# Order of the score and mask products, and the place of the halo's column sums, in a streaming encoder layer

### What does this kernel compute?

```python
def stick_breaking_block(q, k, v, q_pos, k_pos):
    z = jnp.einsum('bhqd,bhkd->bhqk', q, k).astype(jnp.float32) * (SB_DH ** -0.5)
    valid = k_pos[None, :] < q_pos[:, None]
    log_fail = jnp.where(valid, jax.nn.log_sigmoid(-z), 0.0)
    after = lax.cumsum(log_fail, axis=3, reverse=True) - log_fail
    a = jnp.where(valid, jnp.exp(jax.nn.log_sigmoid(z) + after), 0.0)
    return jnp.einsum('bhqk,bhkd->bhqd', a, v.astype(jnp.float32)).astype(v.dtype)
```

### Which lines change?

The two score products of a masked item are issued one after the other, and the two mask products behind them. The halo's rounds have six steps in place of five: VectorE's additions stay in steps 1 to 3, the sums into PSUM and the exp move to step 4, the products with the values and the copies to step 5. A round's gaps are 1.0, 1.0, 1.0, 1.0, 1.0 and 0.8 (sum 5.8) in place of 1.2, 0.8, 0.8, 1.2 and 0.8 (sum 4.8). The other new names hold the values that stood there.

```diff
-            yield 2, tok
+            yield TAIL, tok
+
+    FIRST, TAIL, SG = 4, 2, 0.8
+    HALO_GAPS = (1.0, 1.0, 1.0, 1.0, 1.0, 0.8)
 
     def retention_tokens():
         out = [("own",)]
         for m in range(-2, 8):
-            out += [("smp", m, 0), ("gap", 0.8), ("smp", m, 1), ("gap", 0.8)]
+            out += [("smp", m, 0), ("gap", SG), ("smp", m, 1), ("gap", SG)]
         for r in range(2):
-            for stage in range(5):
-                out += [("hal", r, stage), ("gap", 1.2 if stage in (0, 3) else 0.8)]
+            for stage in range(6):
+                out += [("hal", r, stage), ("gap", HALO_GAPS[stage])]
         return out + [("sb",)] + item_tokens(0, ITEMS_IN_RETENTION)
 
-    FIRST = 4
...
# TensorE, halo_sb
-            elif stage == 3:
+            elif stage == 4:
...
-            elif stage == 4:
+            elif stage == 5:
...
# TensorE, scores
                 ins = pe.matmul(PS[:, b + hp, q0:512], KT[rs, c, blk * 128:(blk + 1) * 128], SQT[rs, c, q0:512],
                                 start=True, stop=False, skip_group_check=True)
-                if it["mask"] is not None:
+            if it["mask"] is not None:
+                for hp in range(2):
                     ins = pe.matmul(PS[:, b + hp, q0:q0 + 128], IDENT, it["mask"], start=False, stop=False, skip_group_check=True)
...
# ScalarE, halo_sb
-                elif stage == 3:
+                elif stage == 4:
...
# VectorE, halo_sb
-            else:
+            elif stage == 5:
```

### What did one profiled run look like?

The page is one execution under the profiler, slowest core; times in us unless marked ns, Lnnn a source line. Parts: engine busy times, 40 slices in busy tenths (PEclk is TensorE's granted clock), DMA queues, the critical chain, the costliest instruction groups (busy, mean ns, idle before and its releaser), DMA issues.

```text
span 2350.7 us, 39070 instructions; the slowest of 8 cores (2341.1 to 2350.7 us)
## 1 busy us (share of the span) xinstructions
PE 1839.9 (78%) x10493; PEld 848.4 (36%) x10676; DVE 1338.1 (57%) x2869; ACT 1429.9 (61%) x2296; POOL 223.8 (10%) x238
## 2 busy tenths in 40 slices
PE   5978587688887777779788778888877888857795
PEld 2544243444433333333333333333333333323342
DVE  2323366555764625676758356564745655574786
ACT  1222243256677566687865769897677989823462
POOL 0000010000000000121111001110000211000231
PEclk9999788799986888899998889999889999988897
DMA  8777574122333471636354212111421121241332
GB/s 148 156 153 179 108 124 97 29 49 52 59 60 107 107 145 41 136 97 146 89 131 150 80 57 72 57 71 65 138 87 55 64 79 38 81 161 54 124 128 81
DMA packets 60527, 226.60 MB, mean 96 GB/s; under 512 B 7120, under 2 KB 25120, under 8 KB 44064
## 3 DMA queue, kind: packets, MB, share of 16 engines
q0 software_dynamic: 20720, 100.00, 22.0%
q1 hardware_dynamic: 35248, 122.01, 14.9%
q10 hardware_dynamic: 4352, 2.10, 0.4%
HBM read 240.57 MB, written 51.25 MB: 124 GB/s over the span
## 4 chain that ended last, share of the span: by engine, by line
PE 44%; DVE 18%; issue 15%; ACT 13%; DMA 8%; DVEq 1%; ACTq 1%; POOL 0%; SPq 0%; POOLq 0%
PE PS L871 9%; PE PS L512 8%; PE PS L969 5%; ACT ARENA L1169 4%; PE PS L863 4%; PE PS L830 3%; ACT ARENA L1165 3%; PE PS L814 3%; PE PS L834 2%; PE PS L849 2%; DMA mk_o<-ARENA 2%; DMA ARENA<-w_in 2%; PE PS L524 1%; ACT ARENA L1334 1%; DVE ARENA L1683 1%
## 5 line engine op out<-in xcount | busy, mean ns | idle before, releaser
L871 PE MATMUL PS<-ARENA 128*128 128x512 bf16 (+1 forms) x2044 | 437.3, 365 | 54.7 <-DVE ARENA L1753 30.6
L1165 ACT ACTIVATE ARENA<-PS 128x1024 f32<-128x1024 f32 (+4 forms) x333 | 299.5, 899 | 178.8 <-PE PS L817 106.6
L1263 ACT ACTIVATE ARENA<-PS 128x1024 bf16<-128x1024 f32 (+3 forms) x320 | 287.5, 898 | 75.4 <-PE PS L834 68.4
L1169 ACT ACTIVATE ARENA<-ARENA 128x1024 bf16<-128x1024 f32 (+4 forms) x333 | 310.7, 933 | 1.4
L512 PE MATMUL PS<-ARENA 128*128 128x512 bf16 (+1 forms) x1050 | 263.4, 403 | 50.6 <-DVE ARENA L1359 23.3
L871 PEld LDWEIGHTS PS<-ARENA 128*128 128x128 bf16 x2080 | 189.1, 102 | 275.5 <-issue 107.7
L1653 DVE TENSOR_TENSOR ARENA<-ARENA 128x1024 bf16<-128x1024 bf16 (+3 forms) x288 | 176.0, 611 | 136.3 <-ACT ARENA L1169 101.2
L814 PE MATMUL PS<-ARENA,KT 64*128 64x512 bf16 (+3 forms) x640 | 160.8, 370 | 66.7 <-ACT ARENA L1263 66.4
L1324 ACT ACTIVATE ARENA<-PS,CONVP 128x512 f32<-128x512 f32 (+1 forms) x220 | 151.4, 699 | 90.5 <-PE PS L871 73.7
L969 PE MATMUL PS<-ARENA 128*128 128x512 bf16 (+1 forms) x732 | 179.2, 393 | 30.5 <-DVE ARENA L1789 29.2
L1936 POOL TENSOR_TENSOR ARENA<-ARENA 128x512 f32<-128x512 f32 (+1 forms) x88 | 144.3, 1640 | 585.4 <-DVE ARENA L1778 585.3
(11 more groups left out here) (189 smaller groups left out, 2218.8 us busy)
## 6 DMA issues: line engine op xcount, KB each, us to landing
ARENA<-w_up SPq DMA_DIRECT2D x30, 1024.0 KB, 5.6
ARENA<-xu POOLq DMA_DIRECT2D x16, 1024.0 KB, 11.9
ARENA<-lnp POOLq DMA_DIRECT2D x24, 512.0 KB, 7.0
ARENA<-w_dn SPq DMA_DIRECT2D x12, 1024.0 KB, 4.9
ARENA<-w_up POOLq DMA_DIRECT2D x10, 1024.0 KB, 10.2
w_up<-ARENA SPq DMA_DIRECT2D x10, 1024.0 KB, 7.0
ARENA<-xo POOLq DMA_DIRECT2D x16, 512.0 KB, 7.9
y_o<-ARENA POOLq DMA_DIRECT2D x16, 512.0 KB, 3.1
```

The lines of the kernel that those rows point to most:

```text
L871: ins = pe.matmul(PS[:, b, 0:n], wslot(*wkey)[:, kc, fc * 128:(fc + 1) * 128], XT[:, kc, c0:c0 + n], start=kc == 0, stop=kc == 7)
L1165: act.activation(out=EXPZ_of(z, rows), in_=z, func=AF.Exp, scale=0.125).then_inc(*mark("expz", *key))
L1169: act.activation(out=sp, in_=EXPZ_of(z, rows), func=AF.Ln, bias=1.0, scale=1.0).then_inc(*mark("sp", *key))
L1263: act.activation(out=ATT[it["x"]][:, :, it["q0"]:512], in_=z_of(it), func=AF.Exp, scale=0.125).then_inc(*read_mark("z", *it["job"]))
```

### How long did it take before?

| | |
|---|---|
| median of 3 runs | 2354.9 us (2352.94 to 2358.82) |
| profiled execution, its own time | 2352.28 us |
| its span (slowest core, core 2) | 2350.7 us |
| spans of the eight cores | 2341.1 to 2350.7 us |
| TensorE busy | 1839.9 us, 78% |
| ScalarE busy | 1429.9 us, 61% |
| VectorE busy | 1338.1 us, 57% |
| chain that ended last | PE 44%, DVE 18%, issue 15%, ACT 13%, DMA 8% |

### What happened to the run time?

Faster: a run takes 1.4% less time than it did.

The changed kernel takes 2323.65 us (median of 4 runs) beside 2356.86 us before (median of 4 runs); the ratio is 0.9864 with a 95% interval of 0.9841 to 0.9886, so some 32 us less. One of the four runs on either side was slow, with the four cores of one die at a lower granted clock (2405.35 us and 2436.82 us); every ratio in this document leaves such runs out.

What follows compares the result with a forecast made beforehand. The prediction put TensorE's in-order work between two attention engines on the path part of the time: 2354.9 - 21 (masked items) - 6 (halo) = about 2328 us, range 2308 to 2345.

Steps and rivals of the forecast that it cites:

- What an item gives back: Masked items, TensorE: products side by side save 0.42 us at 512 columns, 0.26 at 128, some 43 us over 128 items.
- How much of it comes through: Items' loop, bound in part by ScalarE and VectorE: half of TensorE's 43 us counted as gain, 21 us.
- The sums' wait in the halo: Halo, sums behind VectorE's additions: one more stretch of other work, 4 to 5 us, ahead of them saves 6 of 15.3 us.
- The two gap units more are taken from the items' filling, which costs little.: Halo's gaps: two more units of filling come from the items, at little cost; no size given.

### Why was the prediction nearly right in its total and wrong in the halo's part?

The kernel became 33 us faster by the medians (2356.86 to 2323.65), where 27 us were forecast and 2328 us predicted. The main cause is TensorE's time in the masked items: with the new order of the products alone the kernel takes 21 us less (ratio 0.9911, 0.9891 to 0.9931). The rest is the halo: its step and its gaps alone take 16 us off (ratio 0.9932, 0.9914 to 0.9950). The two sum to 37 us, and both together bring 32 (ratio 0.9864, 0.9841 to 0.9886), which the intervals allow.

**What an item gives back.** The forecast was 0.42 us at 512 columns and 0.26 at 128. The trace shows 0.96 to 0.54 us and 0.64 to 0.38, the same numbers. They split into two things that the forecast did not name apart. One is the streaming of a product that now runs beside the other head's, 0.21 us at 512 columns and 0.05 at 128 (by the pitch of like products). The other is two changes between a product on 64 rows and one on 128 rows, which cost 0.10 us each: a product of 128 columns has a pitch of 0.16 us before such a change and some 0.06 among its like. The old order paid that also between the first head's mask and the second head's product, which write different PSUM banks, so it is not a matter of adding into one bank. Over 128 items that is an estimated 26 us for the changes and 17 us for the streaming. The Trainium skill, TensorEngine Tiling (Array Packing), section Key Properties, says that changing the tiling mode drains TensorE. The trace agrees, with 0.10 us a change.

**How much of it comes through.** Half of 43 us was counted, 21; the half was a guess, made since the items' loop is in part bound by ScalarE and VectorE. With the new order alone TensorE's busy time between the halo and the last item fell by 40.7 us on core 7, and the time by 19.8. The path was the one that the forecast named: ScalarE's wait for masked scores fell from 103.5 to 83.8 us on that core, by 19.7. So the place was right by reasoning, and the size of the half was luck. The granted clock did not rise on that core; as a mean over the eight cores it rose from 0.903 to 0.911 behind the first 32 items, and what that brought is not separated.

**The sums' wait in the halo.** The forecast gave 6 us out of 15.3. With the sixth step alone, its gaps cut out of the old ones, the kernel takes 8 us less (ratio 0.9964, 0.9949 to 0.9979), all of it in the halo, 91.3 to 83.4 us on core 7 and 91.1 to 82.3 as a mean over the cores. The mechanism was right and the size a little low. Even 0.6 of a gap ahead of the sums was enough to end their wait, but TensorE's idle time in the halo fell only from 24.9 to 17.2 us on core 7 (length less busy time), since other waits took part of its place.

**The step that failed: "The two gap units more are taken from the items' filling, which costs little."** It looked for a cost and there was a gain. The halo had idle TensorE time (66 us busy in 91), the items behind it had little (137 in 156). The halo took up forty products, 16 of them from the first 32 items. With the step and the gaps, in the old order of products, these items take 147.7 us in place of 156.4 on core 7; with the step alone they stay at 156.6, with the longer gaps alone they take 149.7. So the term belongs to the gaps, and it is 5 to 9 us in these items. Part of it is the clock. Eight of the items took 39.3 us at a granted clock of 0.91; with the products moved away they take 37.5 us on the cores where it is still 0.91, and 34.5 us on those where it is 1.00.

That gain does not all reach the kernel's time. With the longer gaps and no step no change can be told (ratios 0.9994 and 0.9988, intervals of 0.3 to 0.4% on either side): of the 4.8 us that the first 32 items lost as a mean over the cores, the halo, which keeps 6 us of its wait, took back 0.7 and the items behind them 2.3. With the step in place the halo and the first 32 items together lost 14.7 us, and the kernel 16 us, of which the forecast had 6. Whether the two parts bring more together than each alone (16 us against 8 and 3) is within the intervals and stays open.

**What stays open.** Products of zeros of the same length, put back into the masked items, returned about half of what the new order had saved: from the halo to the last item the mean over the cores is 1649.9 us in the changed kernel, 1659.8 with the zeros and 1672.2 in the old order. The granted clock over the items was 0.917, 0.926 and 0.907. That the padding itself held the clock up is an inference, not shown. So how the saving splits between TensorE's time, the order and the clock is not proven; that the new order brings 21 us stands on its own run.

### What carries over to other kernels?

Issue products that use different row halves next to each other and group what uses all rows: here each change between the two cost 0.10 us beyond the columns, at 512 columns and at 128. Before counting on TensorE time given back, read what the engine behind it waits for; here 19.7 us of the 40.7 came through, in ScalarE's wait for masked scores. In a list that several engines run in order, put the consumer of a serial chain at least one stretch of other work behind its last link. And when filling is moved, compare how busy the limiting engine is in the stretch that gives and in the one that takes, and read all stretches afterwards: moving it from one 88% busy to one 73% busy made the first 5 to 9 us shorter, but without the step that took the wait away most of this was lost again elsewhere (3.0 of 4.8 us). Read several cores too: what one core showed of the padding (all of the gain returned in the last slot) did not hold as a mean over eight (half).

### What did the runs show of the hardware?

A change between products on 64 rows and on 128 rows cost TensorE 0.10 us.

The cores of one execution do not get the same clock for the same work. In the kernel with the halo's step and gaps alone, eight items took 34.5 us on six cores, at a granted clock of 1.00 (2.4 GHz), and 37.5 us on the other two, at 0.91.

Not expected: adding TensorE work to the masked items raised the granted clock of the first 32 items from 0.91 to 0.97 on core 7 and from 0.94 to 0.97 as a mean over the cores, and that of the stretch behind them from 0.91 to 0.93 (means 0.915 and 0.922). The padded work cost 12 us of TensorE's busy time there on core 7, and 23 us as a mean over the cores with full records, where its estimated length is 32. In the changed kernel, with the halo's waits gone and 40 products more in it, the granted clock of the halo's stretch was 0.78 in place of 0.69 on core 7. The Trainium skill, TensorE: Matmul & The Clock Gate, section What's actually happening, says that the throttled state is the default and activity releases it. These rows go the same way.
